# Encoder step on eight cores: rows in time order, convolution as shifted multiply-adds, other work at the start and at the feed-forward ends

### What is the reference?

```python
def layer(x, l, ...):
    x = x + 0.5 * swiglu_ffn(rms_norm(x, ffn_norm[l, 0]), ffn_w_in[l, 0], ffn_w_out[l, 0])   # 1024 -> 2 x 2816 -> 1024
    x = x + token_mix(rms_norm(x, mix_norm[l]), ...)
    x = x + cross_attend(rms_norm(x, xattn_norm[l]), mk, mv, xattn_wq[l], xattn_wo[l])       # 4 heads, 256 memory rows
    x = x + 0.5 * swiglu_ffn(rms_norm(x, ffn_norm[l, 1]), ffn_w_in[l, 1], ffn_w_out[l, 1])
def token_mix(h, ...):
    b_gate, c_gate, v, p = split(h @ w_in)                 # 4 x 512
    full = concat(conv_prefix, c_gate * v)                 # conv_prefix: 2 rows, zero for the prompt
    conv_y = w[0] * full[0:L] + w[1] * full[1:1 + L] + w[2] * full[2:2 + L]
    y_a = b_gate * conv_y
    y_b = (per-group matmul of (trailing mean of 2, 4, 8, 16 rows of p) - p) * pool_scale
    return concat(y_a, y_b) @ w_out
mk, mv = split(rms_norm(mem, mem_norm[l]) @ w_kv)          # memory: 256 rows
# y = rms_norm(x, final_norm); the last rows of the convolution and pooling inputs, and mk, mv, are outputs too
```

### What does the change do?

Rows stand in time order: 30 halo rows, 64 own rows, 2 rows of convolution state, 16 sample rows. With that the convolution is one turn by TensorE (four transposes) and multiply-adds on VectorE whose inputs are shifted by one and two rows; rows ahead of the sequence's start are zeroed by `real_rstd`. For block 0 a transposed `x_t` is read from HBM and split where it is; the rows of `x` come later, for the norm. The memory's squares are summed by ScalarE from the memory's rows, read once more. The first unit is handed on in quarters. At the end of each feed-forward the outputs lag the inputs by two blocks instead of one, in four slots of `h_hi`, `h_lo` instead of two. Two small activations load ScalarE's tables ahead of use. The copies of the key and value products are steps of their own.

```diff
-DEC0 = 96
+MAIN_END = HALO + MAIN
+DEC0 = MAIN_END + CW - 1
 R = DEC0 + TD
 RC = P
 POOL_ROWS = R + PS
-CONV_ROWS = R + CW - 1
 OUT_ROWS = NMEM // CORES
 
 UNIT = 2048
 N_RAW, N_SPLIT = 6, 4
 AHEAD = 3
+H_SLOTS = 4
...
-MAT_ID, MAT_POOL, MAT_SHIFT = 0, P, P + GROUPS * R
-N_MAT = MAT_SHIFT + CW * R
+MAT_ID, MAT_POOL, MAT_REAL = 0, P, P + GROUPS * R
+N_MAT = MAT_REAL + 1
...
-    yield from head(v, ("in", f, 0), ("in", f, 1))
+    if v:
+        yield from head(v, ("in", f, 0), ("in", f, 1))
+    else:
+        yield "in", f, 0, 0
+        yield "x_norm",
+        yield "in", f, 1, 0
+        yield "mem_norm",
+        yield from kv_copies(0, 0)
+        yield "in", f, 0, 1
+        yield "in", f, 1, 1
     for j in range(1, NJ):
         if j > 2:
             yield "in", f, j, 0
@@ -84,10 +94,14 @@
         else:
             yield from beside.get(j, ())
             yield "in", f, j, 1
-        yield "out", f, j - 1, 0
-        if j == NJ - 1:
-            yield "turn_h", f, j
-        yield "out", f, j - 1, 1
+        if j < NJ - 2:
+            yield "out", f, j - 1, 0
+            yield "out", f, j - 1, 1
+    yield "out", f, NJ - 3, 0
+    yield "out", f, NJ - 3, 1
+    yield "turn_h", f, NJ - 1
+    yield "out", f, NJ - 2, 0
+    yield "out", f, NJ - 2, 1
...
+    steps = []
+    for n in units:
+        for m in range(MT):
+            steps.append(("kv", l, n // 2, n % 2, m))
+            if n % 2:
+                steps.append(("kv_copy", l, n // 2, m))
+    return steps
+
+
+def kv_copies(l, g):
+    return [("kv_copy", l, g, m) for m in range(MT)]
...
-    yield "mem_ss",
-    yield "turn_x", 0, 0
-    yield "turn_x", 0, 1
-    yield from kv_steps(0, 1)
+    yield "x_in", 0
+    yield "x_in", 1
+    for m in range(MT):
+        yield "kv", 0, 0, 1, m
...
-        yield "conv", l, 0
+        yield "conv", l
         yield "z", l, 2, 1
-        yield "conv", l, 1
         yield "z", l, 3, 0
-        yield "conv", l, 2
         yield "pool", l
         yield "z", l, 3, 1
-        yield "conv", l, 3
         yield "pool_w", l
...
-        h_hi, h_lo = (y[:, 0:4, :].rearrange("p (j c) t -> p j c t", j=2) for y in (y_hi, y_lo))
+        h_hi, h_lo = (y[:, :, :].rearrange("p (j c) t -> p j c t", c=2) for y in (y_hi, y_lo))
...
-        conv = sb("conv", [P, 3, 4, R])
-        conv_0, conv_1, conv_y = (conv[:, i, :, :] for i in range(3))
+        conv = sb("conv", [P, 2, 4, R])
+        conv_y, conv_ya = (conv[:, i, :, :] for i in range(2))
...
-        mem_square = cache_t[:, :, :].rearrange("p k m -> p (k m)")
-        ones = sb("ones", [P, 1])
+        mem_rows = cache_t[:, :, :].rearrange("p (i k) m -> p i (k m)", i=MT)
+        x_t = keys_t[:, 0:4, :].rearrange("p k m -> p (k m)")[:, 0:KC * R].rearrange("p (k t) -> p k t", t=R)
+        preload = sb("preload", [P, 1])
+        real_rstd = sb("real_rstd", [P, DEPTH])
...
-                    sp.dma_start(ident, d["mats"][:, MAT_ID:MAT_ID + P]).then_inc(ident_loaded, 16)
-                    sp.dma_start(x[0:R, :], d["x"]).then_inc(x_loaded, 16)
+                    sp.dma_start(x_t, d["x_t"].rearrange("p (k t) -> p k t", t=R)).then_inc(x_t_loaded, 16)
...
-            half = KC * NMEM // 2
-            for i in range(2):
-                cols = slice(i * half, (i + 1) * half)
-                pool.wait_ge(mem_loaded[i], 16)
-                pool.tensor_tensor(mem_square[:, cols], mem_t[:, cols], mem_t[:, cols], ALU.mult).then_inc(mem_added, 1)
-            for n in range(3):
-                pool.wait_ge(mem_added, n + 2)
-                pool.tensor_tensor(mem_square[:, 0:half], mem_square[:, 0:half], mem_square[:, half:2 * half],
-                                   ALU.add).then_inc(mem_added, 1)
-                half //= 2
+            pool.wait_ge(mem_split, 2)
+            pool.dma_start(x[0:R, :], d["x"]).then_inc(x_loaded, 16)
+            pool.dma_start(mem_rows, d["mem"].rearrange("(i p) e -> p i e", p=P)).then_inc(mem_rows_loaded, 16)
+            pool.dma_start(ident, d["mats"][:, MAT_ID:MAT_ID + P]).then_inc(ident_loaded, 16)
...
+                pool.wait_ge(mats_loaded, 16)
+                pool.wait_ge(rstd_ready, b + 2)
+                pool.tensor_tensor(real_rstd[0:R, l:l + 1], rstd[0:R, b + 1:b + 2], mats[0:R, MAT_REAL:MAT_REAL + 1],
+                                   ALU.mult).then_inc(real_ready, 1)
...
+            act.dma_start(par[:, :], d["par"]).then_inc(par_loaded, 16)
+            act.wait_ge(eps_made, 1)
+            act.activation(preload[:, :], eps[:, :], ACT.Copy)
...
+                        if i == 0 and c < 3:
+                            last.then_inc(first_hi, 1)
...
-                elif kind == "mem_ss":
-                    act.activation(mem_ss[:, :], turn_bank(t)[:, 0:MT], ACT.Copy).then_inc(turn_copied, 1)
-                    wait_turn(act, "mem_ss")
+                elif kind == "x_in":
+                    if step[1] == 0:
+                        act.wait_ge(x_t_loaded, 16)
+                    for k in range(4 * step[1], 4 * step[1] + 4):
+                        act.activation(x_hi[:, k, 0:R], x_t[:, k, :], ACT.Copy, scale=column(gain(0) + k)).then_inc(x_in_hi, 1)
+                elif kind == "x_norm":
+                    norm(0)
+                elif kind == "mem_norm":
+                    act.wait_ge(mem_rows_loaded, 16)
+                    for m in range(MT):
+                        act.wait_ge(mem_squared, m) if m else act.wait_ge(ss_done, 1)
+                        act.activation(square[:, :], mem_rows[:, m, :], ACT.Square,
+                                       accum_out=mem_ss[:, m:m + 1]).then_inc(mem_squared, 1)
+                    act.wait_ge(mem_squared, MT)
                     inverse_root(mem_rstd[:, :], mem_ss[:, :], mem_rstd_ready)
...
+                    if f == 2 * DEPTH - 1 and j == NJ - 1:
+
+                        act.activation(preload[:, :], eps[:, :], ACT.Ln)
...
-                    act.activation(h_hi[:, j % 2, :, 0:R], out[:, 0:2, :], ACT.Copy).then_inc(turn_act, 1)
-                elif kind == "kv" and step[3]:
-                    l, g, m = step[1], step[2], step[4]
+                    act.activation(h_hi[:, j % H_SLOTS, :, 0:R], out[:, 0:2, :], ACT.Copy).then_inc(turn_act, 1)
+                elif kind == "kv_copy":
+                    l, g, m = step[1:]
...
+                    root = rstd[0:R, v:v + 1]
+                    if kind == "z" and g == 0:
+
+                        act.wait_ge(real_ready, l + 1)
+                        root = real_rstd[0:R, l:l + 1]
                     act.activation(into[0:R, :], group_bank(GROUP_OF[kind, l, g])[0:R, :], ACT.Copy,
-                                   scale=rstd[0:R, v:v + 1]).then_inc(group_copied, 1)
+                                   scale=root).then_inc(group_copied, 1)
...
                 elif kind == "conv":
-                    l, c = step[1:]
-                    act.activation(conv_0[:, c, :], turn_bank(t)[:, 0:R], ACT.Copy,
-                                   scale=column(PAR_CONV + (l * CW + 0) * 4 + c)).then_inc(turn_act, 1)
+                    l = step[1]
+                    for c in range(4):
+                        act.activation(conv_y[:, c, :], out[:, c, :], ACT.Copy,
+                                       scale=column(PAR_CONV + (l * CW + CW - 1) * 4 + c)).then_inc(turn_act, 1)
                 elif kind == "turn_b":
                     act.wait_ge(ya_made, step[1] + 1)
-                    act.activation(y_hi[:, 0:4, 0:R], conv_1, ACT.Copy).then_inc(turn_act, 1)
+                    act.activation(y_hi[:, 0:4, 0:R], conv_ya, ACT.Copy).then_inc(turn_act, 1)
...
+                if i:
+                    dve.wait_ge(split_hi, i + 1)
                 if UNITS[i][0] == "kv":
                     for c in range(4):
                         cols = slice(c * 512, (c + 1) * 512)
+                        if i == 0 and c < 3:
+                            dve.wait_ge(first_hi, c + 1)
+                        elif i == 0:
+                            dve.wait_ge(split_hi, 1)
                         last = rest(w_lo[:, i % N_SPLIT, cols], raw[:, i % N_RAW, cols], w_hi[:, i % N_SPLIT, cols],
                                     column(mem_gain(i) + c))
+                        if i == 0 and c < 3:
+                            last.then_inc(first_lo, 1)
...
+                if kind == "x_in":
+                    half = step[1]
+                    dve.wait_ge(x_in_hi, 4 * half + 4)
+                    for k in range(4 * half, 4 * half + 4):
+                        last = rest(x_lo[:, k, 0:R], x_t[:, k, :], x_hi[:, k, 0:R], column(gain(0) + k))
+                    last.then_inc(x_in_split, 1)
...
-                    dve.scalar_tensor_tensor(out=u_rows[0:R, :], in0=group_bank(n)[0:R, :], scalar=rstd[0:R, v:v + 1],
-                                             in1=c_rows[0:R, :], op0=ALU.mult, op1=ALU.mult).then_inc(group_read, 1)
+                    for rows in (slice(0, MAIN_END), slice(DEC0, R)):
```

(128 more changed lines are left out.)

17 lines of the change are left out of this document (7 added, 10 removed).

### What did one profiled run look like?

One profiled execution on the slowest core, in us unless ns is written; L12 is line 12 of the kernel. 1 busy time (PEld: TensorE's weight loads), 2 busy tenths in 40 slices (PEclk: granted clock), 3 DMA queues, 4 the chain that ended last, 5 costly groups with the idle time before them and its releaser, 6 DMA issues.

```text
span 669.4 us, 9625 instructions; the slowest of 8 cores (665.2 to 669.4 us)
## 1 busy us (share of the span) xinstructions
PE 629.7 (94%) x2916; PEld 512.5 (77%) x2916; DVE 519.7 (78%) x473; ACT 472.7 (71%) x514; POOL 25.3 (4%) x43
## 2 busy tenths in 40 slices
PE   0899999988999999999999899999999999999994
PEld 0678888866787887888877788887788788788873
DVE  1689778877888378978788787887888738898784
ACT  3397777777877368767777987777877727977763
POOL 3200000010100010000000000000010000000000
PEclk9999999999999999999999999999999999999999
DMA  8969999999999769999999999999998966999980
GB/s 219 341 221 329 344 338 345 341 318 328 344 308 329 265 180 329 323 346 337 347 337 326 323 337 338 332 342 344 332 338 304 320 239 221 319 328 345 342 297 27
DMA packets 29856, 206.16 MB, mean 308 GB/s; under 512 B 3722, under 2 KB 3850, under 8 KB 5488
## 3 DMA queue, kind: packets, MB, share of 16 engines
q1 hardware_dynamic: 28032, 199.23, 88.8%
q0 software_dynamic: 1776, 6.31, 3.1%
HBM read 204.41 MB, written 1.12 MB: 307 GB/s over the span
## 4 chain that ended last, share of the span: by engine, by line
PE 71%; DMA 12%; ACT 7%; issue 5%; DVE 4%; ACTq 0%; SPq 0%; DVEq 0%
PE psum L764 21%; PE psum L768 21%; PE psum L765 21%; DMA raw<-in_weights 12%; PE psum L776 3%; PE psum L935 2%; PE psum L922 2%; ACT w_hi L460 2%; DVE w_lo L617 2%; ACT w_hi L457 2%; DVE w_lo L622 1%; PE psum L895 1%; ACT L516 1%; ACT gate L516 1%; DVE hidden L669 0%
## 5 line engine op out<-in xcount | busy, mean ns | idle before, releaser
L617 DVE TENSOR_TENSOR w_lo<-raw,w_hi 128x2048 fp32r<-128x2048 f32 x172 | 389.0, 2284 | 9.2 <-ACT w_hi L460 8.9
L460 ACT ACTIVATE w_hi<-raw 128x2048 fp32r<-128x2048 f32 x172 | 328.1, 1917 | 62.9 <-DMA raw<-in_weights 41.2
L764 PE MATMUL psum<-w_hi,x_hi 128*128 128x512 f32 x448 | 180.8, 404 | 3.1 <-DVE x_lo L622 1.9
L765 PE MATMUL psum<-w_hi,x_lo 128*128 128x512 f32 x448 | 175.1, 391 | 0.0
L768 PE MATMUL psum<-w_lo,x_hi 128*128 128x512 f32 x448 | 120.1, 390 | 0.3 <-DVE w_lo L617 0.3
L764 PEld LDWEIGHTS psum<-w_hi,x_hi 128*128 128x128 f32 x448 | 84.1, 188 | 23.7 <-issue 7.3
L768 PEld LDWEIGHTS psum<-w_lo,x_hi 128*128 128x128 f32 x448 | 84.0, 188 | 18.5 <-issue 0.7
L765 PEld LDWEIGHTS psum<-w_hi,x_lo 128*128 128x128 f32 x448 | 84.3, 188 | 16.2
L764 PE MATMUL psum<-w_hi,y_hi 128*128 128x512 f32 x240 | 94.6, 394 | 0.6 <-DVE y_lo L622 0.4
L765 PE MATMUL psum<-w_hi,y_lo 128*128 128x512 f32 x240 | 93.5, 390 | 0.0
L768 PE MATMUL psum<-w_lo,y_hi 128*128 128x512 f32 x240 | 74.0, 389 | 0.0
(11 more groups left out here) (102 smaller groups left out, 397.7 us busy)
## 6 DMA issues: line engine op xcount, KB each, us to landing
raw<-in_weights SPq DMA_DIRECT2D x188, 1024.0 KB, 11.0
cache_t<-in_cache_k_t POOLq DMA_DIRECT2D x2, 1024.0 KB, 11.9
rows_in<-in_cache_v POOLq DMA_DIRECT2D x2, 1024.0 KB, 15.5
rows_in<-in_mem_t SPq DMA_DIRECT2D x2, 512.0 KB, 9.4
pool_w<-in_pool_w POOLq DMA_DIRECT2D x2, 256.0 KB, 8.7
x<-in_x SPq DMA_DIRECT2D x1, 448.0 KB, 12.4
cache_t<-in_final_norm POOLq DMA_DIRECT2D x1, 448.0 KB, 3.6
out_y<-qp SPq DMA_DIRECT2D x2, 224.0 KB, 2.5
```

Of the source, the lines that this page charges most:

```text
L460: last = act.activation(w_hi[:, i % N_SPLIT, :], raw[:, i % N_RAW, :], ACT.Copy)
L617: last = dve.tensor_tensor(w_lo[:, i % N_SPLIT, :], raw[:, i % N_RAW, :], w_hi[:, i % N_SPLIT, :].bitcast(f32), ALU.subtract)
L764: pe.matmul(out, a_hi, hi[:, cols], start=first, stop=False)
L765: pe.matmul(out, a_lo, hi[:, cols], start=False, stop=False)
```

### How fast was the old version?

| | before |
|---|---|
| time, median of 3 runs (lowest, highest) | 670.38 us (669.49, 756.05) |
| time of the profiled execution | 670.89 us |
| its span, slowest core (all cores) | 669.4 us (665.2 to 669.4) |
| PE, DVE, ACT, POOL busy | 629.7, 519.7, 472.7, 25.3 us |
| granted TensorE clock, mean per core | 0.993 to 0.998 |
| DMA | 206.16 MB, mean 308 GB/s |

### What was expected?

DMA and TensorE were taken to share the limit, TensorE binding at the two ends; 3 (start) + 3 (convolution) + 3 (feed-forward ends) + 1.3 (tail) + 1.5 (steps) gave about 12 us, so 658.5 us, range 650 to 667.

### What happened to the run time?

Run time went down by 0.7%.

| | before | changed |
|---|---|---|
| time, median | 670.37 us | 665.35 us (664.26 to 665.79, 4 runs) |
| span, slowest core; median of the cores | 669.4; 667.1 us | 662.6; 662.2 us |
| PE, DVE, ACT, POOL busy | 629.7, 519.7, 472.7, 25.3 us | 623.5, 516.8, 475.4, 18.6 us |
| DMA | 206.16 MB | 207.50 MB |
| granted clock, per core | 0.993 to 0.998 | 0.987 to 0.989 |

The account below looks back on a forecast made before the run.

Parts of the forecast that it names:

- The start: First units: TensorE through them 5 to 7 us earlier, against about 4.5 us of added DMA; 3 us kept as gain.
- the 5 to 7 us foreseen: Start: TensorE gets through the first units this much earlier without GpSimd's squares and block 0's turn of x, among other changes.
- the added 1.5 MB: Start: x_t and the memory rows cost about 4.5 us of DMA at 339 GB/s, partly in the hole at 35 us.
- in case the rows landed late: Start: ScalarE stalls, splits slip, added bytes are not hidden; up to 12 us lost against 9 gained later: 673 us.
- The convolution: Convolution on TensorE: 16 records, 5.9 us, become 8 transposes, 2.1 us; 3 us of the 3.8 kept.
- steps spared: Convolutions: one turn per convolution instead of four spares steps worth perhaps 1.5 us.
- Lag and tail: Feed-forward ends: more products fill waits for hidden, 3 us, about 2 in the last block; tail: table load off path, 1.3 us.
- The forecast's other step: Feed-forward ends: filling the waits for hidden is given back ahead of DMA-bound stretches; 3 us kept of 8.2 us of waits.

### Why was the prediction wrong: the start was booked as a gain and is a loss?

The forecast was 658.5 us, 12 us less than before, with a range of 650 to 667 us; 665.35 us were measured, 5 us less (ratio 0.9927, interval 0.9908 to 0.9947). The direction was right, the size less than half. The main cause of the measured outcome is the longer lag at the feed-forward ends with the logarithm's early table load (4.6 us) and the row order with the convolution by turn and multiply-adds (2.2 us), less 1.2 us that the new start costs. The sum had 4.3, 4.5 and a gain of 3 us for these. The three were measured one on top of the other, in the order convolution, lag, start; in another order they can come out otherwise.

- **The start (forecast 3 us of gain): wrong in sign, and the largest miss.** Its causes on TensorE's side came true: without GpSimd's squares the first w_lo took 2.74 us instead of 6.71, and TensorE began at 11.9 us instead of 15.0 and was through with all the products ahead of the first turn of hidden at 39.3 us instead of 46.9 (medians), even more than the 5 to 7 us foreseen. But its lead ended at ScalarE. The first gate (ScalarE's activation of the first block of the feed-forward) comes only after the norm of x, the memory's squares and root, the key copies and the splits ahead, 13 us of work without a pause from 34.7 us on, and TensorE waited 8.6 us for it. With the old start put back and all else as changed, the ratio was 0.9898 (0.9881 to 0.9915) against 0.9916 (0.9900 to 0.9933) beside it, and the first mixing block began at 141.8 us instead of 145.2. The argument weighed the added 1.5 MB against TensorE's saved time and took the remainder as gain; it named ScalarE's squares as a danger only in case the rows landed late. They landed 18.0 us after their issue at 16.5 us, over 5 us before ScalarE squared them, and the squares cost all the same, by standing ahead of the gate.
- **What the loss is made of.** Without the memory's norm, neither read nor squared, the kernel's ratio was 0.9868 (0.9849 to 0.9888): 0.0048, or 3.2 us, better than the changed kernel. The read of 1 MB alone was worth 1.9 us at the first turn of hidden (the transposes of the first block's result), which came at 47.4 us without the read and at 49.3 us with it (the second kernel also lacked the lag, which acts later). Moving that norm and three splits behind the gate did not help: the first turn came 8 us sooner, at 40.3 us, but the third came at 65.7 us as ever, and the ratio was 0.9926, as TensorE then waited 4.3 us for the key copies behind the norm, and the norm brought two table loads.
- **An idle TensorE costs twice.** Before its wait the granted clock was 1.00, 2.4 GHz; over 40 to 50 us its mean was 0.61, with the level of 1.2 GHz behind the wait. The same steps from the first to the third turn of hidden took 16.8 us in the changed kernel and 14.8 us with the old start, without another wait of TensorE between, so 2.0 us go to the clock. It began 1.6 us later as well, and that makes the 3.6 us that the third turn is late. The Trainium skill, TensorE: Matmul & The Clock Gate, What's actually happening, says that the throttled state is the default and that activity releases it; the trace agrees, as the matmuls behind the wait start 0.43 us apart and 0.23 us later on. The forecast had no term for it.
- **The DMA's lead was won, and used only in the next block.** On the slowest core the stream nearly stood still from 35 to 40 us before (share 0.05) and ran on after (1.03). In the first feed-forward ScalarE's wait for weights fell from 21.8 to 2.1 us, but TensorE, late and full, was the bound then. In the first mixing block the lead counts: with the old start put back ScalarE waited 7.5 us for weights there, in the changed kernel not at all, and the block took 48.3 us against 46.5. So of the 3.4 us that the first feed-forward ends late with the new start, 1.6 are left one block on.
- **The convolution (forecast 3 us, and 1.5 us for steps spared): mis-sized.** With row order and convolution changed alone the ratio was 0.9967 (0.9954 to 0.9979), 2.2 us. TensorE's own saving was even larger than booked, 5.9 us to 1.1 us, as four transposes overlap to 0.57 us. The two mixing blocks took 46.7 and 46.7 us instead of 48.3 and 47.3, which is 2.1 us. Against TensorE's saving stands a wait of 1.1 us for `u_rows`, which is now made in two instructions of 0.74 and 0.76 us instead of one of 0.75. The 1.5 us for spared steps had no row behind them, and the 2.2 us leave no room for them beside the 3. How the rest of TensorE's 4.8 us was lost was not measured.
- **Lag and tail (forecast 3 and 1.3 us): the sum right, the places not, so luck has a part in it.** From 0.9967 to 0.9898 is 4.6 us. But the forecast started from 8.2 us of waits for hidden as if all stood at the ends of the feed-forwards; on the slowest core 3.2 us did, and 5 us stood ahead of the first turn of each feed-forward, which the lag doesn't touch. And it put 2 of its 3 us into the last block, with the load 3.3 us there; measured were 2.2 us (the last block with the tail took 106.0 us instead of 108.2, medians of the cores), of which the table load is 1.28 us. In four kernels on another chip, all with the load early, that block took 107.4 us without the lag and 107.4, 107.0 and 106.4 us with it, so the lag gave 0 to 1 us there. The larger part came elsewhere: at the first feed-forward's end the wait for hidden fell from 2.09 to 0.32 us on one core, and the next block began 2.9 us sooner. The forecast's other step, that such a gain is given back where the DMA is the bound, came true by half: 1.6 of the 2.9 us were lost in the mixing block behind it (48.3 us against 46.7).
- **The table load by itself.** The Trainium skill, ScalarE: Activation LUTs, What ACT_TABLE_LOAD costs, gives about 1283 ns for the load and about 1380 ns more for a drain. This trace agrees with the first (1.28 us). The second does not show: ahead of the first gate the instruction before the load ends at 46.32 us, the load begins at 46.34 and the gate at 47.64. In the tail the root begins 0.3 us behind the square once the load is gone.
- **What stays open.** The price of the new start is 1.2 us by the ratios, whose intervals overlap, and 2.4 us by the begin of the last feed-forward; run beside each other, the three times with the old start (663.57 to 664.54 us) all lie below the three with the new one (664.85 to 665.40 us). On the other chip the changed kernel was not run; there the old start had 0.9894 (0.9855 to 0.9934), and the new one with the memory's norm two steps later 0.9888 (0.9862 to 0.9914), which is no difference. Without the memory's sums the kernel is 0.003 better than with the old start: its first mixing block begins at the same 141.8 us and ends 1.8 us sooner. All that is left of the new start there is `x_t`, the first quarters and the table load; but the kernel with the old start makes the memory's norm, which this one leaves out, so that these three by themselves give 2 us is likely, not shown.

### What carries over to other kernels?

Work taken from one engine at the start goes somewhere: write down, in order, all that the receiving engine does ahead of the first result that the others wait for, and not only its busy share (ScalarE was busy 71 per cent here and had no room at 35 us). A stage that begins sooner gives nothing if the chain behind it ends at the same place: look for the first wait that all engines share, here the first gate, and price the change there. An end of a loop with one dependent step can be filled by letting the independent products lag one more block, where the buffers allow it. And before a total of waits is booked as a gain, list the single waits with their times: of the 8.2 us here only 3.2 stood where the change acts.

### What did the runs show of the hardware?

- GpSimd's sums and VectorE's two-input operations, both on SBUF, slowed each other: VectorE's four pieces took 6.71 us beside GpSimd and 2.73 us without, in the same kernel. A GpSimd instruction on 128x1024 elements took 1.89 us alone (a product) and 2.64 us beside VectorE (a sum). The Trainium skill, GPSIMD Engine Reference, in its table of specifications, names contention between the two where VectorE has two SBUF inputs; the traces agree.
- The clock fell to 1.2 GHz around a wait of 8.6 us in the middle of the kernel. It fell behind a shorter one too, but not always: with row order and convolution changed alone, one core waited 2.30 us for hidden up to 140.3 us, and its mean granted clock from 142 to 145 us was 0.52; another waited 2.09 us at the same place and stayed at 1.00.
- The same kernel before took 670.9 us on one chip and 678.9 us on another. With the old start and all else as changed, ScalarE waited 37.2 us for weights on the first and 71.9 us on the second (units split whole). The ratio of that kernel to the one before was nearly the same on both, 0.9898 and 0.9894. Why the chips differ was not measured.
